# An encoder layer with expert retrieval: VectorE's side work placed anew in four stages

### What does this kernel compute?

```python
def encoder_layer(x, ...):
    h = rms_norm(x, g_mix)
    proj = h @ w_in                       # 2048 x 10240
    qa, ka, va, qb, kb, vb, ga, gb = jnp.split(proj, cuts, axis=-1)
    ...                                   # norm, rotary, dilated windows (3 groups x 4 heads), GQA (8 heads)
    merged = jax.nn.sigmoid(ga) * (oa @ w_br_a) + jax.nn.sigmoid(gb) * (ob @ w_br_b)
    x = x + merged @ w_out
    x = x + peer(rms_norm(x, g_ffn), w_pq, sub_keys, u_emb, v_emb)

def peer(h, w_pq, sub_keys, u_emb, v_emb):
    ...                                   # top 16 of 128 x 128 keys, 8 heads: e (token, 128), g = softmax
        a = jnp.einsum('ckd,cd->ck', u_emb[ec], hc)
        coef = (jax.nn.gelu(a.astype(jnp.float32), approximate=False) * gc).astype(v_emb.dtype)
        return jnp.einsum('ck,ckd->cd', coef, v_emb[ec])
```

### What was edited?

- The projection of queries, keys and values takes 6 turns instead of 8 in each of its four column pairs with rotations (`QKV_EARLY`), and 8 as before in the two others; the gate projection takes 10 instead of 8 in each of its four pairs (`GATE_SLABS`).
- In attention each unit runs two turns, then `rest` of the unit two before, the next unit's maximum, one turn, and the scaling. Before it was one turn, the maximum, two turns, the scaling, and `rest` of the unit one before. The number of turns in the stage stays 48.
- `c_hi` and `c_lo` of a block are made after the second slab of the block before, not after the first slab of their own.
- In the second half's dot products the stored weights are first used at block 7, not 4 (`GE_LAG`).
- In the first half `match1` waits for DVE's own last read of it and no longer for PE's `picks_free`; the write of `pick2` waits for that now.

```diff
--- before.py
+++ after.py
@@ -45,8 +45,10 @@
 EARLY = HB // 2
 
 G_TURNS, U_TURNS, V_TURNS = 32, (4, 120), 66
+QKV_EARLY, QKV_EVEN = (0, 1, 3, 4, 6, 12), (1, 3, 5, 7, 9, 11, 13, 15)
+GATE_SLABS = (0, 2, 3, 5, 7)
 SPANS = TOK // SPAN
-GE_RING, GE_LAG, W_CHUNKS = 8, 4, 4
+GE_RING, GE_LAG, W_CHUNKS = 8, 7, 4
 NEG = -1.0e30
 LOWEST = -3.0e38
 
@@ -659,17 +661,21 @@
                 enter(act, "act", n)
                 g0 = table_g0[h][1]
 
-                def blocks(i):
+                def coef_hi(at_block, par):
+                    b = bass.ds(at_block, 1)
+                    if h == 0:
+                        act.activation(c_hi[:, par, :], coefs[:, b, :].rearrange("p a t -> p (a t)"), ACT.Copy).then_inc(c_hi_ready, 1)
+                    else:
+                        act.activation(c_hi[:, par, :].rearrange("p (s m) -> p s m", m=SPAN),
+                                       coefs2[:, :, b, :].rearrange("p s a m -> p s (a m)"), ACT.Copy).then_inc(c_hi_ready, 1)
+
+                def blocks(i, last=False):
                     for j in range(2 * BODY):
                         split_hi(i * (2 * BODY) + (g0 + j), j)
-                        if j % 2 == 0:
-                            b = bass.ds(i * BODY + j // 2, 1)
-                            if h == 0:
-                                act.activation(c_hi[:, j // 2 % 2, :], coefs[:, b, :].rearrange("p a t -> p (a t)"),
-                                               ACT.Copy).then_inc(c_hi_ready, 1)
-                            else:
-                                act.activation(c_hi[:, j // 2 % 2, :].rearrange("p (s m) -> p s m", m=SPAN),
-                                               coefs2[:, :, b, :].rearrange("p s a m -> p s (a m)"), ACT.Copy).then_inc(c_hi_ready, 1)
+                        if j % 2 == 1 and not (last and j == 2 * BODY - 1):
+                            coef_hi(i * BODY + (j // 2 + 1), (j // 2 + 1) % 2)
+
+                coef_hi(0, 0)
 
                 def consumed(b):
                     act.wait_ge(c_hi_ready, b)
@@ -686,7 +692,7 @@
                     with act.Fori(0, HB // BODY - 1) as i:
                         blocks(i)
                 act.dma_start(total[h][:, :, :], yr[1]).then_inc(x1_in1, 16)
-                blocks(HB // BODY - 1)
+                blocks(HB // BODY - 1, True)
                 if h == 0:
                     consumed(HB)
                     load_weights(3)
@@ -763,11 +769,11 @@
                     for i in range(first, end):
                         body(i)
 
-            def stream(ph, r):
+            def stream(ph, r, beside=(1, 3, 5, 7)):
                 def pair(i):
                     for j in range(2 * SPC):
                         split_lo(i * (2 * SPC) + (ph["g0"] + j), j)
-                        turns(r, j % 2)
+                        turns(r, 1 if j % SPC in beside else 0)
                 repeat(r, 0, ph["pairs"], pair)
 
             def inverse_root(own, mean, root, out, tmp):
@@ -809,7 +815,7 @@
 
                     for j in range(2 * SPC):
                         split_lo(i * (2 * SPC) + (ph["qkv"]["g0"] + j), j)
-                        turns(r, j % 2)
+                        turns(r, 1 if j in (QKV_EARLY if tiles == 2 else QKV_EVEN) else 0)
                         if j >= SPC and tiles:
                             norm_step(i, j - SPC, tiles, beside)
 
@@ -897,10 +903,12 @@
                 maxima(0)
                 for u in range(N_UNITS):
                     if u:
-                        turns(r, 1)
+                        turns(r, 2)
+                    if u >= 2:
+                        rest(u - 2)
                     if u + 1 < N_UNITS:
                         maxima(u + 1)
-                    turns(r, 2 if u < 14 else 1)
+                    turns(r, 1 if u < 15 else 0)
                     dve.wait_ge(exp_done, N_UNITS * r + u + 1)
                     if u < 8:
                         own.after(dve, dve.reciprocal(ust[:, u, 6:7], ust[:, u, 4:5]))
@@ -911,13 +919,12 @@
                             ins = dve.tensor_scalar(prob[:, u % 2, t * TOK:(t + 1) * TOK], prob[:, u % 2, t * TOK:(t + 1) * TOK],
                                                     ust[:, u, 6 + t:7 + t], None, ALU.mult)
                         ins.then_inc(p_ready, 1)
-                    if u:
-                        rest(u - 1)
+                rest(N_UNITS - 2)
                 rest(N_UNITS - 1)
                 leave(dve, "dve"); n += 1
 
                 enter(dve, "dve", n)
-                stream(ph["gate"], r)
+                stream(ph["gate"], r, GATE_SLABS)
                 leave(dve, "dve"); n += 1
 
                 enter(dve, "dve", n)
@@ -1070,14 +1077,17 @@
 
                     span = slice(SPAN * i, SPAN * (i + 1))
                     if i:
-                        dve.wait_ge(picks_free, i)
+                        dve.wait_ge(picks_ready, i)
                     dve.tensor_tensor(match1[:, :, :], iota8[:, :, :], sel_key[:, 0, span].unsqueeze(1).to_broadcast([P, NKEYS, SPAN]),
                                       ALU.is_equal).then_inc(matched, 1)
+                    if i:
+                        dve.wait_ge(picks_free, i)
                     dve.tensor_tensor(pick2[:, :, :], iota[:, :].unsqueeze(1).to_broadcast([P, SPAN, NKEYS]),
                                       sel_key[:, 1, span].unsqueeze(2).to_broadcast([P, SPAN, NKEYS]), ALU.is_equal)
                     dve.wait_ge(matched, i + 1)
                     dve.tensor_tensor(pick1[:, :, :], match1[:, :, :].rearrange("p k m -> p m k"),
-                                      sel_w[:, span].unsqueeze(2).to_broadcast([P, SPAN, NKEYS]), ALU.mult).then_inc(picks_ready, 1)
+                                      sel_w[:, span].unsqueeze(2).to_broadcast([P, SPAN, NKEYS]),
+                                      ALU.mult).then_inc(picks_ready, 1)
 
                 def weigh_span(i):
 
@@ -1151,17 +1161,21 @@
 
                 enter(dve, "dve", n)
 
+                def coef_lo(b):
+                    dve.wait_ge(c_hi_ready, HB * h + b + 1)
+                    if h == 0:
+                        dve.tensor_tensor(c_lo[:, b % 2, :], coefs[:, b, :], c_hi[:, b % 2, :].bitcast(F32),
+                                          ALU.subtract).then_inc(c_lo_ready, 1)
+                    else:
+                        dve.tensor_tensor(c_lo[:, b % 2, :].rearrange("p (s m) -> p s m", m=SPAN), coefs2[:, :, b, :],
+                                          c_hi[:, b % 2, :].bitcast(F32).rearrange("p (s m) -> p s m", m=SPAN),
+                                          ALU.subtract).then_inc(c_lo_ready, 1)
+
+                coef_lo(0)
                 for j in range(2 * HB):
                     split_lo(table_g0[h][1] + j, j)
-                    if j % 2 == 0:
-                        dve.wait_ge(c_hi_ready, HB * h + j // 2 + 1)
-                        if h == 0:
-                            dve.tensor_tensor(c_lo[:, j // 2 % 2, :], coefs[:, j // 2, :],
-                                              c_hi[:, j // 2 % 2, :].bitcast(F32), ALU.subtract).then_inc(c_lo_ready, 1)
-                        else:
-                            dve.tensor_tensor(c_lo[:, j // 2 % 2, :].rearrange("p (s m) -> p s m", m=SPAN), coefs2[:, :, j // 2, :],
-                                              c_hi[:, j // 2 % 2, :].bitcast(F32).rearrange("p (s m) -> p s m", m=SPAN),
-                                              ALU.subtract).then_inc(c_lo_ready, 1)
+                    if j % 2 == 1 and j < 2 * HB - 1:
+                        coef_lo(j // 2 + 1)
                     turns(1, (j + 1) * V_TURNS // (2 * HB) - j * V_TURNS // (2 * HB))
                 leave(dve, "dve"); n += 1
 
```

### Where does the old version spend its time?

How to read it: one execution, slowest core, us unless ns; L and a number is a source line. 1 busy time by engine, 2 the same in 40 slices (tenths; PEclk the granted TensorE clock), 3 DMA queues, 4 the chain that set the end, 5 groups by cost and what they waited for, 6 DMA issues and landing times.

```text
span 3797.7 us, 55865 instructions
## 1 busy us (share of the span) xinstructions
PE 3362.9 (89%) x21532; PEld 3036.1 (80%) x21534; DVE 2981.3 (79%) x3639; ACT 1414.7 (37%) x1966; POOL 711.7 (19%) x516
## 2 busy tenths in 40 slices
PE   8997998890798648998889999999998999999997
PEld 6875998790676537987889989988777899998876
DVE  4663445548899787788779999989887899999987
ACT  4544443431444313433432333334443233334443
POOL 0000000000122342222211112203222222223321
PEclk9999999995899868999999999999999999999999
DMA  6660655461698888999878877869999999999998
GB/s 204 193 182 22 181 174 190 154 211 67 257 343 320 308 298 316 366 352 366 327 272 315 312 257 280 292 236 384 380 377 395 378 404 405 399 401 376 389 362 320
DMA packets 237677, 1117.08 MB, mean 294 GB/s; under 512 B 25424, under 2 KB 25808, under 8 KB 168400
## 3 DMA queue, kind: packets, MB, share of 16 engines
q1 hardware_dynamic: 149248, 528.55, 39.5%
q0 software_dynamic: 73728, 536.90, 36.7%
q10 hardware_dynamic: 14544, 49.58, 3.5%
HBM read 1096.06 MB, written 18.87 MB: 294 GB/s over the span
## 4 chain that ended last, share of the span: by engine, by line
PE 64%; DVE 22%; DMA 7%; ACT 4%; issue 2%; DVEq 1%; ACTq 0%; SPq 0%; PEldq 0%
PE ps L1203 17%; PE ps L1198 14%; PE ps L1250 13%; PE ps L1445 11%; DVE rows L725 6%; DMA w<-v_emb 4%; PE ps L1237 4%; DVE w_lo L715 3%; DVE w_lo L735 2%; ACT w_hi L346 1%; PE ps L1288 1%; DVE acc L730 1%; DMA coefs<-weights 1%; DMA w<-w_in 1%; DVE pick L1079 1%
## 5 line engine op out<-in xcount | busy, mean ns | idle before, releaser
L715 DVE TENSOR_TENSOR w_lo<-w,w_hi 128x1024 fp32r<-128x1024 f32 x752 | 917.5, 1223 | 559.4 <-ACT w_hi L346 556.6
L346 ACT ACTIVATE w_hi<-w 128x1024 fp32r<-128x1024 f32 x752 | 797.2, 1061 | 1247.5 <-PE ps L1203 387.3
L328 POOL DMA_INDIRECT rows<-u_emb,eidx x256 | 377.2, 1473 | 2056.7 <-DVE dots L725 1127.7
L730 DVE SCALAR_TENSOR_TENSOR acc<-rows,coef,acc 128x2048 f32<-128x2048 f32 x256 | 600.1, 2344 | 2.2 <-DMA rows<-v_emb,eidx 2.2
L725 DVE CUSTOM_DVE_ANT_0 rows<-rows,h 128x2048 f32<-128x2048 f32 x256 | 582.8, 2284 | 2.8 <-ACTq L255 2.8
L328 POOL DMA_INDIRECT rows<-v_emb,eidx x256 | 334.3, 1306 | 994.2 <-DVE acc L730 961.2
L390 ACT ACTIVATE w_hi<-ps 128x1024 fp32r<-128x1024 f32 x256 | 263.0, 1028 | 475.5 <-PE ps L1237 469.6
L735 DVE TENSOR_TENSOR w_lo<-ps,w_hi 128x1024 fp32r<-128x1024 f32 x256 | 312.3, 1220 | 45.6 <-ACT w_hi L390 45.0
L1250 PE MATMUL ps<-ht_hi,w_lo 128*128 128x256 f32 x2048 | 292.5, 286 | 35.9 <-DVE w_lo L735 35.6
L1250 PE MATMUL ps<-ht_hi,w_hi 128*128 128x256 f32 x2048 | 307.7, 293 | 2.4 <-ACT w_hi L390 2.4
L1198 PE MATMUL ps<-w_hi,ht_hi 128*128 128x512 f32 x1024 | 280.3, 396 | 26.6 <-ACT w_hi L346 26.6
(11 more groups left out here) (185 smaller groups left out, 4392.5 us busy)
## 6 DMA issues: line engine op xcount, KB each, us to landing
w<-w_in SPq DMA_DIRECT2D x320, 512.0 KB, 3.8
w<-u_emb SPq DMA_DIRECT2D x256, 512.0 KB, 7.2
w<-v_emb SPq DMA_DIRECT2D x256, 512.0 KB, 7.9
w<-w_out SPq DMA_DIRECT2D x64, 512.0 KB, 4.9
w<-w_pq SPq DMA_DIRECT2D x64, 512.0 KB, 4.7
w<-w_br_b SPq DMA_DIRECT2D x32, 512.0 KB, 4.5
w<-w_br_a SPq DMA_DIRECT2D x16, 512.0 KB, 3.9
weights<-stash ACTq DMA_DIRECT2D x32, 256.0 KB, 5.4
```

The lines of the kernel that those rows point to most:

```text
L328: pool.indirect_dma_start(rows[:, n_ % ROWS, :], None, emb, bass.IndirectOffsetOnAxis(ap=eidx[:, t, c:c + 1], axis=0)).then_inc(row_in[n_ ...
L346: act.activation(w_hi[:, j % 2, :, :], w[:, j % RING, :, :], ACT.Copy).then_inc(hi_ready, 1)
L715: dve.tensor_tensor(w_lo[:, j % 2, :, :], w[:, j % RING, :, :], w_hi[:, j % 2, :, :].bitcast(F32), ALU.subtract).then_inc(lo_ready, 1)
L730: dve.scalar_tensor_tensor(acc[:, t, :], row, coef[:, t, c:c + 1], acc[:, t, :], ALU.mult, ALU.add).then_inc(used, 1)
```

### What were the times without the change?

| | |
|---|---|
| median of 3 runs | 3798.97 us (3794.2 to 3802.17) |
| profiled execution | 3799.49 us, span 3797.7 us |
| PE busy | 3362.9 us (89%) |
| DVE busy | 2981.3 us (79%) |
| ACT busy | 1414.7 us (37%) |
| memory traffic | 1117.08 MB, mean 294 GB/s |
| chain that ended last | PE 64%, DVE 22%, DMA 7%, ACT 4% |

### What did the forecast say?

It took DVE to set the pace in the projection's column pairs and attention's chain, with late stored weights in the second dot-product half. 14 + 24 - 3 + 9 + 5 + 1 = 50 us, so 3749 us, range 3728 to 3775.

### Faster or slower?

Change in run time: -1.2%.

The changed kernel takes 3752.11 us, the median of four runs (3742.88 to 3768.97), against 3800.52 us for the kernel before (four runs, the three above and one more, 3794.2 to 3802.17). The medians are 48 us apart. The ratio, taken over all runs, is 0.9881, 95% interval 0.9842 to 0.9919: 45 us faster, with 31 to 60 us inside the interval. Its profiled execution took 3755.91 us, its span is 3754.1 us.

The account below looks back on a forecast made before the run.

Parts of the forecast that it names:

- attention: Second request's attention: two turns ahead of DVE's waits for ScalarE's high half and scores gain 24 of 38 us.
- the projection: Second request's projection: taking out eight turns relieves DVE by 18 us; 14 of 25.6 us of PE idle gained.
- the stored weights: Second dot-product half: first use at block seven, not four, removes most of the stand behind a 32.38 us transfer; 9 us.
- coefficient halves made a block ahead: Both output halves: PE idles less, of 16.5 us in the first, part of it late weights; 5 us gained together.
- the gates: Gate projection: takes the eight turns with 44 us of idle DVE; transfers rise from 347 towards 395 GB/s; 3 us lost.
- the key match: First dot-product half: the earlier key match gains 1 us.
- The fear behind the discount: Attention: with three turns on end gathers must follow faster than before, so only 24 of 38 us were counted.
- The discount for the transfers: Second dot-product half: PE idles 15 us, but DMA is already 96% busy at 387 GB/s, so 9 us counted.

### Why was the prediction right, and where it missed?

The forecast was 3749 us, a gain of 50 us; the kernel took 3752.11 us and gained 45 us (ratio 0.9881, interval 0.9842 to 0.9919). Its order of sizes held: attention first, then the projection and the stored weights. One of its six steps failed, the 5 us for coefficient halves made a block ahead, and two others, the gates and the key match, met their size while their mechanism was not shown. That the sum came so near is in part luck: attention gave about 4 us more than forecast and hid most of the 5 us that didn't come.

**The main cause is the order of DVE's work in the second request's attention.** With that order alone in the old kernel the time fell by 28 us (ratio 0.9927, 0.9902 to 0.9952), and the stage from 180.9 us, the mean of four traces, to 152.0 us with the same 48 turns and the same 138 us of DVE work. It takes away idle time of DVE, the engine whose chain set the pace there: 25.1 us in which DVE, right after it had released a unit to PE, asked for the high half of the last unit's result, which ScalarE makes only behind its copy of the transposes just released, and 13.0 us in which the scores weren't ready. Of the first 4.0 us stayed; of the second only the wait at the start of the stage stayed, 6.6 us, as the forecast had it. With the low half of the result one unit later and nothing else, the gain was 16 us and the wait for scores grew to 19.5 us; the second turn ahead of the maximum gave the rest. A better start handed over by the projection is excluded: attention took 152.0 us behind an unchanged projection and 181.7 us behind the relieved one. The forecast for this step was 24 us; the averaged stage times show 27.7 us. The fear behind the discount, gathers that arrive late, came true only in small: 4.3 us in the changed kernel, at 330 GB/s where the old stage moved 283 GB/s.

**Fewer turns in the projection: mechanism right, size close.** The forecast took 14 us for relieving DVE of eight turns inside the column pairs with rotations. PE's waits for the low half of the weights fell from 19.2 to 5.6 us and the projection from 290.4 to 278.2 us in the mean of four traces each, 12 us. One pair of traces alone shows 17.6 us, as the stage varies by 4 to 5 us from run to run. Where in the pair the six turns stand made no difference that the times could show (3797.57 us spread out, 3799.18 us placed early, with only the turns moved). Eight gathers went with the turns, but PE's wait for the high half of the weights, where a late slab shows, stayed at 4.4 and 4.5 us.

**The gates give back 3 us, as forecast, but not shown to be for the reason forecast.** The step was that faster transfers make slabs late there. DVE had 44 us to spare and took 16.6 us more work (156.10 to 172.71 us busy), and the stage moved 386 GB/s instead of 347. Yet PE's idle time in gates and branches was 19.1 us before and 18.2 us after; what grew is its busy time, from 258.5 to 261.8 us, with a granted clock of 0.98 and 0.96. Two traces with the old gates, those of the kernels that only changed attention, have 261.3 and 260.7 us busy at 0.96 and 0.97 as well, so the cause of the 3 us stays open. Moving the eight turns alone gained 7 us (ratio 0.9981, 0.9964 to 0.9997); the stage means give 12.2 less 3.0.

**The stored weights seven blocks behind: 7 us, forecast 9.** DVE stood 9.9 us for the load of the gate weights and PE behind it 8.7 us; after, neither stands. In the first 52 us of that stage PE was busy 43.34 us before and 50.24 us after, 6.9 us more, about the whole gain. The discount for the transfers was right to be made, and its number was a little small: the stage now opens at 413 GB/s, and DVE meets new waits of 5.3 us on gathered rows. This part was not run alone; its effect is read from the stage in six kernels that use the weights at block four (495.2 us) and two at block seven (488.3 us).

**The step that failed: coefficient halves a block ahead were to gain 5 us, and gain none that can be seen.** The step took 5 us, over both output halves, out of PE's idle time there (16.5 of 375 us in the first), and put only the rest of it down to late weights. In the first half 13.7 us of that idle time were waits on `c_hi`, and moving `c_hi` ahead took none of it away: PE's idle time in that half was 16.9 us before, 21.0 us with this part alone and 18.4 us in the changed kernel. ScalarE makes `w_hi` from a slab that has just landed and `c_hi` behind it, so in the old order a late slab shows as a wait on the last of the two. (4.9 of the 13.7 us are the first product's, where ScalarE had stood behind the last store of gate weights.) With only this part changed the first output half has 20.4 us of waits on `w_hi` in place of 13.7 + 2.1 + 0.2 us on the three, the half takes the same time (387.3 us in the mean in either form), and the kernel 3801.53 us against 3803.43 us (ratio 0.9991, 0.9974 to 1.0008). That interval by itself would still admit 5 us; it is the waits and the halves' times that speak against them. That the slabs are late because of the row gathers beside them was shown by leaving out those 132 gathers and keeping DVE's arithmetic: ScalarE's waits for slabs in the first output half fell from 127.8 to 5.3 us, PE's from 18.1 to 0.6 us, and the kernel took 3715.86 us, 36 us less, in its one run. The evidence was in the profile before the change: ScalarE waited 93.1 us, 45 times, for slabs in that half, in the same list as PE's nine waits on `c_hi`. The Trainium skill says, in "DMA: Bandwidth & Descriptors", section "Issuing engines are not separate DMA queues", that transfers issued from SP, ACT and POOL run on the same 16 DMA engines and interleave; the run without gathers agrees, as the median landing time of a `v_emb` slab in the first output half was 4.3 us there and 7.8 us with them.

**The earlier key match gives at most 1.4 us**, forecast 1. DVE's 8.4 us of waits ahead of the match didn't go away: 6.5 us of them now stand one instruction later, ahead of the write of `pick2`, so that 1.9 us are gone at most. And PE was busy 307.56 of 315 us there before the change. This part was not run alone, and the difference is within the spread of that stage.

**The 4.5 us that the last stage of the changed kernel's profile took longer** are no more than the spread between runs: in five traces of the old form it took 378.9 to 387.1 us, and 383.1 us with the coefficient part alone. That fits a difference between runs; no run shows a cause.

### What carries over to other kernels?

- In a chain that passes between engines, don't let an engine consume a result that it has only just set going elsewhere: put the filler work between releasing the other engine and asking for its answer, enough of it to cover the answer's time (here two turns of 2.3 us for 4.1 us of transposes and scores), and let less urgent results wait a round.
- When an engine makes two things in a row behind one load, a consumer's wait is listed under the last of them. Before moving the second ahead, look at what the maker itself waited for; if it is a transfer, the wait only changes its name.
- A stage's time in one pair of traces can be off by 5 us in 290. Kernels that change other stages are free samples of this one, and their means added up to 44 to 45 us here, where the times gave 45 us with an interval of 31 to 60.
- A wait that a change removes in one place has to be looked for one instruction later: the key match lost 8.4 us of waits, and 6.5 us stood at the next write.

### What did the runs show of the hardware?

- PE's busy time in a stage is not its need. The same 1536 matmuls of the first output half took 375 us from first to last and were busy 361 us of them when weight slabs came late, and took and were busy 349 us when they came in time (mean 395 to 398 ns against 389 ns, at a granted clock of 0.98 and 1.00). Part of it is the clock: in the changed kernel's output halves it fell to the lower level, 1.2 GHz, behind PE's four longest waits for `w_hi` (4.0, 2.4, 3.2 and 3.6 us), for 3 to 7 us each time. The rest isn't: in the second half the matmuls were busy 358 us of 370, with the granted clock at 1.00 over the half. The Trainium skill, "Perfetto Trace Analysis", section "Identifying the Most-Contended Engine", warns that matmul busy time is a poor measure of how near the limit PE is; this case agrees, with 12 us too many in 349.
- The transfers moved 413 GB/s over 52 us at the start of the second dot-product half, with PE busy 97% of the time, and 405 GB/s over the next 436 us, with PE busy 99%. In the output halves, at 364 to 373 GB/s, PE stood for slabs. The mean rate therefore didn't tell whether transfers were the limit; the consumer's waits did. The Trainium skill, "DMA: Bandwidth & Descriptors", section "Where 436 GB/s comes from", puts the ceiling of the fabric at 435 GB/s and calls about 358 GB/s the bound for transfers from HBM; on this one core the stretches at 405 and 413 GB/s lie above the second figure and under the first.
